# The odd layer's values computed first, for all head pairs at once, with tokens stationary; then queries and keys pair by pair

## The edit

- Phase "cv" stands ahead: 8 slots, one for each feature tile k. A slot computes the values of all 16 heads (1024 columns, 2 groups of 512) for all 184 tokens with tokens stationary and weights moving. Tokens 0 to 119 (V1 = 120) by `product`, three products for each group; tokens 120 to 183 with their high and low parts side by side as one stationary tile of 128 columns, two products for each group. They accumulate in PSUM banks 0 to 3 over the 8 slots.
- For that DVE writes the low part of each token tile in another order (two instructions), so that high 120 to 183 and low 120 to 183 are neighbours.
- A cv slot needs one feature tile of the weights of all 8 pairs, so the 8 chunks of values lie in eight fixed places of `w_early`, are all waited for ahead of the first split, and are given free together by the last one. SP loads them behind the first five chunks of queries and keys.
- Tokens now lie on partitions in the values, so the norm is a column (`norm_column`, three small products). After the last cv slot ACT and DVE scale PSUM into `vC` for all pairs. The values' copies, sums, scalings and turns of each pair go.
- Phase "c" has 16 slots, two for each pair: queries, then keys. The lags of scores (4), exponential (5), turn (7), outputs (9) and copies (10) stay as numbers of slots. `pair_at` counts from the queries' slot. DVE takes the keys and the queries at lag 2, ACT the low keys at lag 2.
- `k_low` is read out in two copies (64 and 120 columns) because of the new order; scores' bias, exponentials and their normalised form stay in `bt`. Softmax weights are turned as 120 and 64 rows in place of 92 and 92.

The diff, cut to its core:

```diff
+    s += [("cv", k) for k in range(KT)] + [("c", i) for i in range(16)]
+    s += [("oo", i) for i in range(6)] + [None, ("oo", 6), ("oo", 7)]
...
+        if CHUNKS[c][0] == "cv":
+            first = [(region, n) for _, region, n in free].index((EARLY, CHUNKS[c][1]))
+        else:
+            first = min(range(len(free)), key=lambda k: free[k])
...
+LOADS[_cv:_kq + 5] = [*range(_kq, _kq + 5), *range(_cv, _kq)]
...
-            q, r = divmod(s - lag - C0, 3)
+            q, r = divmod(s - lag - C0, 2)
...
+            def norm_column():
+
+                pe.wait_ge(rms_done, ROOT_AT["od"])
+                mm(ps[0:V1, OB, 2 * P:2 * P + 1], rms_b[:, 0:V1], ident[:, 0:1], start=True, stop=True)
+                for a in (0, HD):
+                    last = mm(ps[a:a + HD, OB, 2 * P + 1:2 * P + 2], rms_b[:, V1:W], ident[:, 0:1], start=True, stop=True)
+                last.then_inc(ss_done, 1)
...
+                elif phase == "cv":
+                    pe.wait_ge(xb_low, KT + i + 1)
+                    hi, lo = parts(c)
+                    for g in range(2):
+                        w = slice(g * S, (g + 1) * S)
+                        product(ps[0:V1, V_BANK + g, :], (xb[:, i, 0, 0:V1], xb[:, i, 1, NQ:W]), (hi[:, w], lo[:, w]), i == 0, i == KT - 1)
+                        both = xb[:, i, :, :].rearrange("p z n -> p (z n)")[:, V1:W + NQ]
+                        mm(ps[:, V_BANK + 2 + g, :], both, hi[:, w], start=(i == 0), stop=False)
+                        last = mm(ps[:, V_BANK + 2 + g, :], both, lo[:, w], start=False, stop=(i == KT - 1))
...
             def split(c):
 
-                act.wait_ge(landed[raw_place(c)[0]], LANDINGS[c])
+                for e in range(c, CV_LAST + 1) if CHUNKS[c] == ("cv", 0) else (c,):
+                    act.wait_ge(landed[raw_place(e)[0]], LANDINGS[e])
...
-                copy(k_low[:], ps[:, K_BANK + q % 2, W:2 * W]).then_inc(k_low_done, 1)
+                copy(k_low[:, V1:W], ps[:, K_BANK[q % 2], W:W + NQ])
+                copy(k_low[:, 0:V1], ps[:, K_BANK[q % 2], W + NQ:2 * W]).then_inc(k_low_done, 1)
...
+                if past(s) == ("cv", 7):
+                    act.wait_ge(chunk_used, after_chunk("cv", 7))
+                    act.wait_ge(odcol_done, 1)
+                    copy(vC[0:V1, 0, :], ps[0:V1, V_BANK, :], rcol_c[0:V1, 0:1]).then_inc(vC_act, 1)
+                    for m in (2, 3):
+                        copy(vC[HD:P, m, :], ps[HD:P, V_BANK + m, :], rcol_c[HD:P, 1:2]).then_inc(vC_act, 1)
...
-                q = pair_at(s, 1)
-                if q:
-                    keys_c(q)
...
                 q = pair_at(s, 2)
-                if q == 0:
-                    keys_c(q)
-                q = pair_at(s, 3)
                 if q is not None:
                     queries_c(q)
-                    values_c(q)
+                    keys_c(q)
```

More of the change, by code:

```diff
@@ L137, in _places @@
     for c in range(U0, len(CHUNKS)):
-        first = min(range(len(free)), key=lambda k: free[k])
+        if CHUNKS[c][0] == "cv":
+            first = [(region, n) for _, region, n in free].index((EARLY, CHUNKS[c][1]))
+        else:
+            first = min(range(len(free)), key=lambda k: free[k])
         _, region, n = free[first]
@@ L235, in build @@
         row_sum, row_scale = small[:, 101:102], small[:, 102:103]
+        rcol_c = small[:, 96:98]
         front = ExitStack()
@@ L482, in _ @@
                 sp.dma_start(x_all[:, a:b, :], xT[:, a:b, :]).then_inc(x_landed[n], 16)
-            for c in range(3, len(CHUNKS)):
+            for c in LOADS[3:]:
                 load(c)
@@ L630, in outputs_c @@
                     pe.wait_ge(oP_dve, q)
-                for k in range(2):
+                else:
+                    pe.wait_ge(vC_act, 3)
+                    pe.wait_ge(vC_dve, 3)
+                g, r = divmod(q, 4)
+                for plane, rows, a in ((g, slice(0, V1), 0), (2 + g, slice(0, HD), P)):
                     for hd in range(2):
-                        c = slice(k * P + hd * HD, k * P + (hd + 1) * HD)
-                        last = mm(ps[hd * HD:(hd + 1) * HD, OB, hd * HD:(hd + 1) * HD], vC[0:KC, q % 2, c], ptC[0:KC, q % 2, c],
-                                  start=(k == 0), stop=(k == 1))
+                        h = slice(hd * HD, (hd + 1) * HD)
+                        last = mm(ps[h, OB, h], vC[rows, plane, r * P + hd * HD:r * P + (hd + 1) * HD],
+                                  ptC[rows, q % 2, a + hd * HD:a + (hd + 1) * HD], start=(a == 0), stop=(a == P))
                 last.then_inc(pv_done, 1)
@@ L790, in use @@
                             last = mm(ps[h0:h0 + NQ, Q_BANK, 0:P], xo[:, k, :], raw_tile(c, k), start=(k < 2), stop=(k >= KT - 2))
-                    if part == 2 and q >= 2:
-                        pe.wait_ge(v_sum, q - 1)
-                    for k in range(0 if part == 1 else KT):
-                        if i == 0:
-                            pe.wait_ge(xb_low, KT + k + 1)
-                        last = pair_product(ps[:, bank, :], tile(c, k), xb[:, k, :, :], k == 0, k == KT - 1)
+                    else:
+                        if q == 0:
+                            pe.wait_ge(vC_act, 1)
+                        if q == 1:
+                            pe.wait_ge(vC_dve, 1)
+                        if q >= 2:
+                            pe.wait_ge(k_sum, q - 1)
+                        for k in range(KT):
+                            last = pair_product(ps[:, K_BANK[q % 2], :], tile(c, k), xb[:, k, :, :], k == 0, k == KT - 1)
                 elif phase == "oo":
@@ L1265, in residual_low @@
                     dve.wait_ge(xb_act, KT * n + m + 1)
-                    stt(out=dst[:, 1, :], in0=x[:, m, :], scalar=gain[:, g:g + 1], in1=dst[:, 0, :].bitcast(F32), op0=mul, op1=sub
-                        ).then_inc(xb_low, 1)
+                    for a, b, to in ((0, V1, NQ), (V1, W, 0)) if n else ((0, W, 0),):
+                        last = stt(out=dst[:, 1, to:to + b - a], in0=x[:, m, a:b], scalar=gain[:, g:g + 1],
+                                   in1=dst[:, 0, a:b].bitcast(F32), op0=mul, op1=sub)
+                    last.then_inc(xb_low, 1)
             def gate(q):
```

189 lines of the change are left out of this document (91 added, 98 removed).

## What the kernel has to compute

```python
def odd_mixer(h, w_qkv, rpb, w_out):          # h is rmsnorm(x, od_norm)
    qkv = (h @ w_qkv).reshape(B, S, 3, C_HEADS, HEAD_DIM)      # 16 heads of 64
    o = neighbourhood_attention(qkv[:, :, 0], qkv[:, :, 1], qkv[:, :, 2], rpb)
    return o.reshape(B, S, ODD_WIDTH) @ w_out
# neighbourhood_attention: per head, softmax(q k^T / 8 + bias) v, over keys of all 8 rows
# and of 16 columns around the query's
```

## Where the time went without the edit

| what | us |
|---|---|
| median of 3 runs (lowest 465.89, highest 486.63) | 466.33 |
| the profiled execution | 465.96 |
| its span on core 1, the slowest | 464.0 |
| spans of the other cores | 461.4 to 462.9 |

### Profiler output for the unedited kernel

The page is one execution under the profiler, slowest core; times in us unless marked ns, Lnnn a source line. Parts: engine busy times, 40 slices in busy tenths (PEclk is TensorE's granted clock), DMA queues, the critical chain, the costliest instruction groups (busy, mean ns, idle before and its releaser), DMA issues.

```text
span 464.0 us, 7361 instructions; the slowest of 8 cores (461.4 to 464.0 us)
## 1 busy us (share of the span) xinstructions
PE 436.4 (94%) x2762; PEld 348.7 (75%) x2762; DVE 267.5 (58%) x446; ACT 227.6 (49%) x405; POOL 61.5 (13%) x66
## 2 busy tenths in 40 slices
PE   1999999998999989899999999999989999899995
PEld 0688877776657979899999999999879994333531
DVE  1858556674554264899988885676657662312101
ACT  2833555665545355657766673565555542401201
POOL 1200503251434100060000000011100000000000
PEclk9999999999999999999999999999999999999999
DMA  7975223020134659999998778976499997999992
GB/s 192 324 237 153 69 76 118 24 68 1 45 112 153 216 163 314 323 344 330 323 359 262 245 223 265 323 238 216 169 302 326 348 355 242 316 337 343 323 326 87
DMA packets 33602, 106.61 MB, mean 230 GB/s; under 512 B 3936, under 2 KB 5728, under 8 KB 33568
## 3 DMA queue, kind: packets, MB, share of 16 engines
q1 hardware_dynamic: 32672, 104.72, 69.5%
q10 hardware_dynamic: 896, 1.44, 1.1%
HBM read 105.88 MB, written 0.26 MB: 229 GB/s over the span
## 4 chain that ended last, share of the span: by engine, by line
PE 83%; ACT 5%; DVE 4%; issue 3%; DMA 2%; POOL 1%; SPq 0%; ACTq 0%; DVEq 0%
PE ps L511 24%; PE ps L666 13%; PE ps L512 10%; PE ps L504 5%; PE ps L505 4%; PE ps L506 4%; PE ps L751 4%; PE ps L572 2%; PE ps L591 2%; DMA x_all<-in_xT 2%; PE ps L790 2%; PE ps L564 2%; ACT w_hi L886 1%; ACT sw L886 1%; PE ps L667 1%
## 5 line engine op out<-in xcount | busy, mean ns | idle before, releaser
L511 PE MATMUL ps<-xb,w_hi 128*128 128x368 f32 x240 | 70.6, 362 | 1.9 <-DVE w_lo L1162 0.9
L511 PE MATMUL ps<-xb,wf_hi 128*128 128x368 f32 x240 | 70.2, 361 | 0.7 <-DVE xb L1266 0.5
L512 PE MATMUL ps<-xb,w_lo 128*128 128x184 f32 x240 | 59.5, 248 | 0.0
L512 PE MATMUL ps<-xb,wf_lo 128*128 128x184 f32 x240 | 59.2, 247 | 0.0
L1162 DVE TENSOR_TENSOR w_lo<-w_raw,w_hi 128x512 fp32r<-128x512 f32 (+2 forms) x37 | 34.6, 941 | 22.6 <-ACT w_hi L886 22.5
L511 PEld LDWEIGHTS ps<-xb,w_hi 128*128 128x128 f32 x240 | 45.2, 188 | 2.9 <-DVE w_lo L1162 1.7
L511 PEld LDWEIGHTS ps<-xb,wf_hi 128*128 128x128 f32 x240 | 45.1, 188 | 1.4 <-DVE xb L1266 0.7
L512 PEld LDWEIGHTS ps<-xb,w_lo 128*128 128x128 f32 x240 | 45.9, 191 | 0.0
L512 PEld LDWEIGHTS ps<-xb,wf_lo 128*128 128x128 f32 x240 | 45.9, 191 | 0.0
L886 ACT ACTIVATE w_hi<-w_raw 128x512 fp32r<-128x512 f32 (+2 forms) x37 | 27.1, 741 | 13.9 <-PE ps L512 6.0
L504 PE MATMUL ps<-xn_hi,w_hi 128*128 128x512 f32 (+1 forms) x48 | 22.7, 474 | 11.0 <-DVE xn_lo L1361 10.8
(11 more groups left out here) (267 smaller groups left out, 990.9 us busy)
## 6 DMA issues: line engine op xcount, KB each, us to landing
w_early<-in_w_u SPq DMA_DIRECT2D x36, 512.0 KB, 14.6
w_early<-in_w_d SPq DMA_DIRECT2D x24, 512.0 KB, 12.0
w_raw<-in_w_u SPq DMA_DIRECT2D x19, 512.0 KB, 10.8
w_early<-in_w_c SPq DMA_DIRECT2D x12, 512.0 KB, 6.8
w_raw<-in_w_d SPq DMA_DIRECT2D x11, 512.0 KB, 9.4
w_late<-in_w_u SPq DMA_DIRECT2D x10, 512.0 KB, 16.9
w_raw<-in_w_B SPq DMA_DIRECT2D x16, 256.0 KB, 2.8
w_raw<-in_w_eo SPq DMA_DIRECT2D x8, 512.0 KB, 5.1
```

The costliest lines, as they stand in the source:

```text
L511: mm(halves(dst[:, 0:2 * n], n), lhs[0], pair, start=first, stop=False, skip_group_check=True)
L512: return mm(dst[:, 0:n], lhs[1], pair[:, 0, :], start=False, stop=final, skip_group_check=True)
```

## On the chip

The kernel needs nearly the same time, 0.43% less.

| | before | after |
|---|---|---|
| median of the runs, us | 466.55 | 464.3 |
| ratio after to before, 95% interval | | 0.9957, 0.9941 to 0.9973 |
| slowest core's span in the profiled execution, us | 464.0 | 462.3 |
| odd layer's first product to `u1`'s first product, us | 71.0 to 71.1, by core | 68.66 to 68.68, by core |
| `u1`'s first product to the end, us | 66.9 to 67.0, by core | 66.9 to 67.9, by core |

By the ratio the kernel is 0.4% faster, 2.0 us. The last two rows split the gain: the stage that was changed gives back 2.3 us on every core, the end of the program takes up to 1.0 us of it again.

A forecast was written before the change was run, and what follows sets the result against it. PE was taken to bound the kernel, with DMA second and only 2.1 us to spare. Terms -20.6 + 18.8 + 0.5 - 2.6 + 1.6 = -2.3 us, so 466.33 - 2.3 = 464.0 us, range 461.7 to 467.8.

The forecast's parts named there:

- Goes from PE: Odd layer's pairs on PE: eight value chunks with turns, 2.57 us each, go, -20.6 us; 4.62 us a pair is left.
- Products: New values slots on PE: 80 products of 512 columns at 0.235 us each come, +18.8 us.
- by columns: Rival for the values' products: at the old 0.54 ns a column they take 22.1 us; +1.0, 467.3 us; chance 0.07.
- isolated gap: Values' products priced by columns over 2.4 GHz plus 2.5 ns: 17.3 us come, 15.0 go; whole sum near no change.
- Norm column: Odd layer's norm on PE: three small products come, +0.5 us, between 0.3 and 1.0.
- Waits that go: PE's waits before the first keys (0.5 us) and two before scores (2.1 us) go, -2.6 us, between 1.5 and 2.6.
- Border: From values to pairs: scaling out the accumulated values is covered by PE's work, 0 us; uncovered up to 2.8 us, once.
- Ring: ACT and DVE links between pairs sum to 5.02 us against PE's 4.62: 0.4 us for four pairs, +1.6 us.
- ring hides: Rival for the pairs: the ACT and DVE loop stays under 4.62 us, PE stays full; -3.9, 462.4 us; chance 0.14.
- ring slower: Rival at six pairs' scores: the ACT and DVE loop takes 5.6 us a pair; +2.0, 468.3 us; chance 0.15.
- Transfers: Weight loads: 75 chunks take 118 us, the queue should not run dry, last landing near 451 to 452; cost 0.
- fourth rival: Weight loads: eight places freed together idle the queue over 4 us; landing at 457, end 466 us; chance 0.07.

The follow-up runs named there:

- e1: Changed kernel with DVE's minimum of the scores moved ahead of split, queries and keys: 67.44 to 67.45 us ahead of `u1`, mean span 462.5 against 462.8.
- e6: Changed kernel with tokens 120 to 183 computed by three products of 64 stationary columns instead of two of 128: 468.04 us beside 467.10 of the kernel before.
- e5: Kernel before, without the root and inverse of the odd layer's norm: 466.50 us beside 467.10 of the kernel before.
- e9: Changed kernel with DVE's minimum first and seven late loads earlier: 462.38 us beside 466.68 to 466.80 of the kernel before.
- e2: Changed kernel with the first seven late-region loads no longer waiting for the norm's sum: mean span 461.2 us against 462.8.
- e8: Changed kernel with the last three loads of `d1`'s weights bringing half their columns: mean span 461.0 us beside 463.3 of the kernel before.
- e4: Changed kernel again, unaltered, as reference: mean span 462.8 us against 463.6 of the kernel before; no whole time.
- e10: Changed kernel again, unaltered, as a second reference: mean span 462.6 us against 463.5 of the kernel before; no whole time.

## Looking back

### Why the prediction was right, and where not

464.0 us was forecast with a range of 461.7 to 467.8; 464.3 was measured, and within 2% was right. Its steps, summed start to start on the slowest core of each kernel where nothing else is said:

- **Goes from PE, -20.6.** The values' chunks (18.9) and turns (1.6) took 20.5 us in the kernel before. The steady pair that is left was said to be 4.62 us of PE and is 4.55 (e1).
- **Products, +18.8.** 18.9, of which 80 x 0.233 = 18.6; the rest is lost where the kind of product changes. The stationary count is without effect down to 64 (e6). The rival "by columns", 0.54 ns each, falls: the new form keeps 0.46 ns. So does the near no change that the Trainium skill's isolated gap would have given (TensorE: Matmul & The Clock Gate, Back-to-back issue gap): the trace has 0.233 us where its rule gives 216 ns for 512 columns, and 0.29 us (2.31 for the eight pairs of products of a keys chunk) where it gives 235 ns for 368 and 184. Each product is dearer than that rule has it, and the short ones most.
- **Norm column, +0.5.** From 335.66 to 336.07 us on the slowest core, 0.4.
- **Waits that go, -2.6.** All went, and they had cost more than the 2.6 us that the waits show: against the same stretches without a wait, the first keys chunk took 0.78 us longer, the keys chunk ahead of the first scores 1.47 and the turned weights ahead of the second 0.91 (343.53 to 344.66 against 373.19 to 373.41), 3.2 in all. The reason was only partly right: the norm was 0.75 of it (e5); the rest came from somewhere else in the first pairs.
- **Border, 0.** PE is full until 345 and the queries follow; no wait is shown, and the last product of the values takes 0.1 us more than the others.
- **Ring, +1.6.** The mechanism was right, 5.02 us summed and 4.99 measured, though single links were off and made up for each other: ACT's short operations took 1.12 us instead of 1.32, the split 2.34 instead of 2.21. The term was mis-sized in the number of pairs: two pay the full 0.44, two a part, 1.2 in all (e1). The rivals "ring hides" and "ring slower" fall.
- **A term that was not in the sum, about +1.0.** What stays on PE was put at its old price. The 64 products of outputs (L634, now L668) took 2.75 us and take 3.83; the query chunks in front of them give back 0.4; scores and turned weights, read in e9 where no ring is in them, take 0.4 more. Why the outputs cost more with 120 and 64 rows than with 92 and 92 was not tried. One set of outputs, start to start, was 370.65 - 370.26 = 0.39 us and is 0.47:

```profile
362.71 0.55 PE L668 MATMUL ps<-ptC,vC 120*64 120x64 f32 x8
363.18 0.33 PE L652 MATMUL ps<-cst,bt 128*120 128x128 f32 x1
```

- **Transfers, 0.** This step failed. "It should not run dry" holds behind 336 us, but "the last chunk lands near 451 to 452" does not: it lands at 455.70 on the slowest core, where `u1` to the end takes 1.0 us more than the floor of 66.9. The sum took 75 chunks at 1.57 us, 118 us; from the first issue into `w_late` to the last landing they took 124.5 us, as long as the 74 before. The prediction had named waits of `d1` for DMA as a sign that it is wrong, and they are there. It also took core 1's 2.1 us for the slack of all cores. e2 and e8 take the loss away from both sides. The fourth rival had the right end, a landing after 455, but the wrong place (a queue idle at about 336 to 339, where the share is 1.00 on the slowest core) and 2 us for what is 1.0 there.

That the stage came out as forecast (-2.34 against -2.3) is partly luck: the waits gave 0.6 us more than the term for them and the ring took 0.4 less, which made up for the +1.0 that was left out. That the total came out 0.3 from the forecast is luck as well, since up to 1.0 us at the end was not in the sum, and in e4 and e10 more was lost there.

Why did the landing hardly move, though the queue's rest at 385 us was used? Two rows of one core (1) each, before and after: windows of the transfers while the norm is made.

```profile
326.00:331.00 5.00, 4.54 (x39) 3.95 (x39) 3.06 (x5) 3.04 (x7) 1.38 (x2) 1.00 0.35 139
331.00:335.00 4.00, 4.00 (x31) 4.00 (x30) 2.90 (x4) 3.50 (x5) 0.00 (x0) 1.00 0.33 108
```

```profile
326.00:331.00 5.00, 5.00 (x25) 4.03 (x24) 3.31 (x8) 3.42 (x6) 1.46 (x2) 1.00 0.11 46
331.00:335.00 4.00, 4.00 (x20) 3.29 (x19) 3.85 (x5) 3.97 (x5) 0.00 (x0) 1.00 0.27 71
```

5 us at 139 - 46 = 93 GB/s and 4 us at 108 - 71 = 37 GB/s are 0.61 MB, a little more than one chunk of 512 KB, that came ahead of 335 us and no longer do. The eight cores bear it out in the mean: in the first 9 us of the odd layer 1.36 MB came before and 0.69 now. At 1.6 us a chunk this takes back some 2 us of the 3 that the filled rest gives: 100 us into the odd layer the changed kernel is 0.26 MB ahead in the mean of the cores (30.72 against 30.46), 0.8 us of transfer. The estimate of 451 to 452 held none of this loss, and no tail (below). The shares of the two are an estimate; what is shown is that an earlier start (e2) and fewer bytes (e8) each remove the waits.

### What to carry to other kernels

When a tuned stage gets faster, compare the slack of each stream that runs beside it with the gain, on every core (here 0.1 to 3.7 us before a gain of 2.3), and take a landing from the measured one moved by what changes ahead of it, not from bytes over a mean rate. In a loop of two in-order engines write down the ring link by link, start to start: its sum against the period of the bound engine tells whether shorter work passes, and the cure is often to move the one short operation that closes the ring (here a minimum) ahead of the long ones. Two limits that are near each other hide each other's experiments: try both edits together as well as apart. And when a term changes the shape of what it feeds (here the outputs' operands), price that too.

### What the runs showed of the hardware

The 16 DMA engines of a core did not finish together, and the load was complete only when the last packets were through. The mean busy share of the 16 engines (each digit in tenths) and GB/s from 445 to 460 us, in slices of 0.375 us: the kernel before on core 1 and on core 0, then the changed kernel on core 3, its slowest, then e2 on core 0.

```profile
DMA  9899999988999799999999974200000000000000
```

```profile
DMA  9998998999977754311000000000000000000005
```

```profile
DMA  9999999999998999856221111000000000000000
GB/s 361 317 306 306 361 295 371 328 317 371 339 317 295 382 415 361 328 229 229 120 109 66 55 55 55 33 22 11 0 0 0 0 0 0 0 0 0 0 0 0
```

```profile
DMA  9999999979965312110000000000000000059870
```

On core 3 of the changed kernel the rate falls below 240 GB/s at 451.4 us and the last packets come at 455.5, 4 us later, at 55 and then 22 GB/s. The tail differs by core, in both kernels: before, full share falls to nothing within some 1.5 us on core 1 and takes 3 to 4 us on core 0, and the last 0.25 MB take 1.3 to 3.1 us before and 1.6 to 3.3 in the changed kernel, where 335 GB/s would make it 0.75. On the slowest core 451 to 452 was thus the time when the bulk was through; on core 1, the one of the prediction, the rate holds until 453.2 us. Why the engines drift further apart on one core than on another is not settled. Neither is why the same kernel lost 0 to 1.0 us behind `u1` in its first profile and up to 3.2 in e10.
